# All 24 weight tiles of the second block's merged projection as plain 32-bit products

### Which function is being tuned?

```python
def hybrid_mixer(x, w_in, ...):
    p = x @ w_in                                   # (256 x 1024) @ (1024 x N_IN)
    s_z, s_xbc, s_dt, rw, gq, gk, gv, gg, ga = _split(p, IN_SPLITS_2)
    y_ssd = ssd_mixer(s_z, s_xbc, s_dt, ...)
    y_rwkv = rwkv7_mixer(rw, ...)
    y_gla = gla_mixer(gq, gk, gv, gg, ga, ...)
    y = jnp.concatenate([y_ssd, y_rwkv, y_gla], axis=-1)
    return y @ w_out
```

### What was edited?

One constant goes from 12 to 24. It is the number of leading units that are taken as plain products, so no unit is split any more.

```diff
 N_UNITS = 24
-N_PLAIN = 12
+N_PLAIN = 24
 UNIT_SIZES = [DT * P] * 18 + [DT * N_TOKM // 2] * 2 + [DT * P] * 4
```

### Where does the old version spend its time?

One profiled execution on the slowest core, in us unless ns is written; L12 is line 12 of the kernel. 1 busy time (PEld: TensorE's weight loads), 2 busy tenths in 40 slices (PEclk: granted clock), 3 DMA queues, 4 the chain that ended last, 5 costly groups with the idle time before them and its releaser, 6 DMA issues. The chain is left out here.

```text
span 2021.8 us, 38457 instructions
## 1 busy us (share of the span) xinstructions
PE 1891.1 (94%) x16400; PEld 1330.3 (66%) x16410; DVE 806.9 (40%) x1647; ACT 615.9 (30%) x1177; POOL 53.1 (3%) x58
## 2 busy tenths in 40 slices
PE   7999998899997998899999999889898999999996
PEld 6889998889996887744444444378775444344433
DVE  5756666756664566411111111154733111111112
ACT  4554444554444432211111111143313111111112
POOL 0500000400000000000000000000000000000000
PEclk9999999999999999999999999999999999999998
DMA  7245554245541335599999999633339999999991
GB/s 277 99 137 186 186 188 162 84 146 188 186 148 61 95 102 209 224 396 426 428 426 425 427 427 427 267 121 107 109 143 398 429 426 427 425 426 427 427 426 74
DMA packets 54144, 540.41 MB, mean 267 GB/s; under 512 B 8624, under 2 KB 9552, under 8 KB 16464
## 3 DMA queue, kind: packets, MB, share of 16 engines
q1 hardware_dynamic: 53968, 537.83, 66.4%
HBM read 536.76 MB, written 1.05 MB: 266 GB/s over the span
## 5 line engine op out<-in xcount | busy, mean ns | idle before, releaser
L2766 PE MATMUL experts_psG<-places_gu,experts_xc 128*64 128x512 f32 x1344 | 298.3, 595 | 5.1 <-DMA places_gu<-in_moe_up 5.1
L438 DVE TENSOR_TENSOR ring_low<-ring_raw,ring_high 128x1024 fp32r<-128x1024 f32 x180 | 224.2, 1248 | 154.2 <-ACT ring_high L432 154.0
L432 ACT ACTIVATE ring_high<-ring_raw 128x1024 fp32r<-128x1024 f32 x180 | 189.1, 1054 | 156.1 <-PE ffn_ps L555 91.3
L2766 PEld LDWEIGHTS experts_psG<-places_gu,experts_xc 128*64 128x64 f32 x1344 | 97.6, 137 | 198.6 <-issue 188.7
L2696 DVE SCALAR_TENSOR_TENSOR experts_yc_low<-experts_psD,experts_slot_gate,experts_yc_high 128x512 fp32r<-128x512 f32 x64 | 48.0, 751 | 387.7 <-ACT experts_yc_high L2730 387.7
L553 PE MATMUL ffn_ps<-first_x_high,ring_high 128*128 128x256 f32 x704 | 198.5, 282 | 0.0
L555 PE MATMUL ffn_ps<-first_x_high,ring_low 128*128 128x256 f32 x704 | 198.1, 281 | 0.0
L554 PE MATMUL ffn_ps<-first_x_low,ring_high 128*128 128x256 f32 x704 | 197.4, 280 | 0.0
L2686 DVE TENSOR_TENSOR experts_sig<-experts_sig,experts_psG 128x256 f32<-128x256 f32 x64 | 27.0, 421 | 368.7 <-ACT experts_sig L2718 368.7
L2766 PE MATMUL experts_psG<-weights_gu,experts_xc 128*64 128x512 f32 x704 | 161.6, 611 | 10.0 <-issue 7.5
L2718 ACT ACTIVATE experts_sig<-experts_psG 128x256 f32<-128x256 f32 x64 | 24.5, 383 | 422.1 <-PE experts_psG L2766 422.1
(11 more groups left out here) (508 smaller groups left out, 3352.8 us busy)
## 6 DMA issues: line engine op xcount, KB each, us to landing
ring_raw<-in_w SPq DMA_DIRECT2D x90, 1024.0 KB, 4.9
places_gu<-in_moe_gate SPq DMA_DIRECT2D x42, 2048.0 KB, 25.6
places_gu<-in_moe_up SPq DMA_DIRECT2D x42, 2048.0 KB, 27.1
places_d<-in_moe_down SPq DMA_DIRECT2D x32, 2048.0 KB, 27.4
weights_gu<-in_moe_gate SPq DMA_DIRECT2D x22, 2048.0 KB, 23.9
weights_gu<-in_moe_up SPq DMA_DIRECT2D x22, 2048.0 KB, 25.5
weights_d<-in_moe_down SPq DMA_DIRECT2D x16, 2048.0 KB, 24.8
experts_d_more<-in_moe_down SPq DMA_DIRECT2D x16, 2048.0 KB, 24.0
```

Of the source, the lines that this page charges most:

```text
L432: act.activation(self.high[:, n % AHEAD], self.raw_half(n), ACT.Copy).then_inc(self.rounded, 1)
L438: dve.tensor_tensor(self.low[:, n % AHEAD], self.raw_half(n), self.high[:, n % AHEAD], ALU.subtract)\
L2766: ins = pe.matmul(out, xc[:, kk], wgu[gu[0]][:, kk, :, j * S:(j + 1) * S], start=kk == 0, stop=kk == DT - 1)
```

### How fast was the old version?

| | before |
|---|---|
| median of 3 runs | 2027.16 us |
| profiled execution: its time | 2023.08 us |
| profiled execution: its span | 2021.8 us |
| instructions | 38457 |
| TensorE (PE) busy | 1891.1 us, 94% |
| weight load (PEld) busy | 1330.3 us, 66% |
| VectorE (DVE) busy | 806.9 us, 40% |
| ScalarE (ACT) busy | 615.9 us, 30% |
| HBM traffic over the span | 266 GB/s |

### What happened to the run time?

About level: a run takes 0.25% more time than it did.

| | before | after |
|---|---|---|
| median of 15 runs | 2026.37 us | 2030.25 us |
| ratio to before, 95% interval | | 1.0025 [1.0015, 1.0035] |
| profiled span | 2021.8 us | 2026.3 us |
| instructions | 38457 | 37993 |
| TensorE busy | 1891.1 us | 1901.1 us |

The account below looks back on a forecast made before the run. TensorE was taken to set the pace: 11.5 us added for plain products less 3.6 us of returned waits is 7.9 us, so 2027.16 + 7.9, about 2035 us, between 2029.5 and 2041 us.

Parts of the forecast that it names:

- TensorE sets the pace of the stage: In the changed stage, from 702 us to the last unit, TensorE idles only for waits of 2.2, 1.1 and 0.7 us.
- the split work ran beside it: 24 roundings on ScalarE and 24 subtractions on VectorE, 1.225 us each, mostly ran beside TensorE; removing that part gives nothing.
- The price of a unit: On TensorE a plain unit takes 3.54 us, a split one 3.06 us; 24 x 0.48 = 11.5 us added.
- The short waits: TensorE's waits for VectorE's state update (1.1 us) and a ScalarE copy (0.7 us) go, 1.8 us a layer.
- only 3.6 us come back in all: Over both layers, only the 1.1 and 0.7 us waits of TensorE return, 3.6 us, set against 11.5 us added.
- way to no slowdown: Shorter instruction stream removes the 2.2 us issue wait, activation subtractions free the mixer: about 2026 us; chance within 0.2% 0.20.
- The other half of that way to no slowdown: Two activation subtractions, 2 x 1.225 us a layer, had held the mixer's chain unseen by busy time; 4.9 us back.
- The sum: Whole kernel: 11.5 us added on TensorE less 3.6 us of waits, 7.9 us, so about 2035 us.
- No new wait on weight buffers: Buffers are held until TensorE has used them; with four and units of 3.5 us, no new wait.

### Why was the prediction right, and which terms were off?

**Outcome.** About 2035 us, slower by 7.9 us, was forecast; the kernel went from 2026.37 to 2030.25 us, ratio 1.0025 [1.0015, 1.0035]. The direction and the main mechanism held, and the time lies at the low end of the stated 2029.5 to 2041 us. That it lies inside is in part luck: the price of the products was put 2.2 us too low, and what comes back about 6.7 us too low, and the two errors partly cancel. The main cause is TensorE's price for the products: one plain 32-bit product of 256 columns takes 0.43 us (two records, 0.216 us apart), the three rounded products that it replaces 0.36 us. With the split work kept on the other engines but unread, the kernel took 2030.33 us, the same as the change. With the old products and two weight loads held back it took 2020.48 us. The stretch from unit 12 to the next stage was 56.3 us with plain and 50.9 and 51.1 us with split products in these two kernels, which differ in the products, in the number of weight buffers and in the times of loads, and have no issue wait in either. Two layers of that are 10.6 us; the kernel before was slowed by 6.65 us of waits and half clock that went with the change, and so the loss measured is smaller.

The Trainium skill, page "FP8 and Floating Point Precision", section "TensorE Precision Notes", says that a true 32-bit product takes four passes through the array, and the reduced form reads 32-bit values cut to fewer bits. The trace agrees with the order: 0.43 to 0.36 us is 1.2. Four to three would be 1.33; that takes a reduced product as one pass, which the section does not say.

**That TensorE sets the pace of the stage, and that the split work ran beside it: right.** VectorE and ScalarE lost 10.3 and 8.6 us in the first layer's stretch, and putting that work back lengthened the stretch by only 0.3 us.

**The price of a unit, 0.48 us more as a plain one: right in kind, too low in size.** The stretch after the change is 56.01 us, and 50.88 and 51.10 us with split products and two weight loads held back; the difference of 10.04 us over two layers, with the 3.7 us of short waits that went, makes 13.7 us for 24 units, 0.57 us each. The error was to compare two units in unlike surroundings: unit 11 took 3.54 us as a plain one, but unit 14 takes 3.65 us as a plain one against 3.06 us as a split one. Unit 14 follows small products of the recurrence, and there the first record of either form is followed 0.1 us later than usual (0.32 against 0.216 us plain, 0.22 against 0.12 us split); unit 11 follows wide products and has no such loss, so only the split figure held it. Halves of units between steps of the recurrence differ by half as much: 1.93 us plain, 1.64 us split.

**The short waits, 1.1 and 0.7 us a layer, come back: right in size, half right in reason.** Both are gone after the change. TensorE arriving later is the main reason; that the other two engines arrive earlier matters little, since with their work put back only 0.2 us of waiting returned.

**That only 3.6 us come back in all: too little, and the largest error.** The 2.2 us issue wait went too (1.5 us in the second layer), and so did a stretch at half clock behind it: 721.05 to 724.80 us had a granted clock of 0.54. Together they cost the kernel before 6.65 us, which is what holding back two loads gave back in its stretches, with every matmul kept. The prediction had this wait only in its way to no slowdown, and put it down to a shorter instruction stream. What the runs show is the order of the loads: with two loads held back the wait went though the stream was as long as before, and with a burst it came back though the stream was the short one. In the kernel before, the loads up to tile 15 waited until TensorE was through with the unit whose buffer they take, and those from tile 16 on only until that unit was split, in one queue; at the change from one to the other four tiles of 0.5 MB left at once, the transfer engines were full for about 5 us, and TensorE stood idle behind them. With plain units only, each load waits for TensorE and no such burst forms. Sending four tiles together in the kernel after brought a wait of 1.2 and 1.3 us back, 1.5 and 1.6 us of stretch. That the delayed thing is TensorE's code is inferred: the wait has no releaser but "issue", and in each of the four waits a code packet starts as the burst ends and TensorE goes on 2.2 to 2.4 us later. The other half of that way to no slowdown, that the subtractions for the activations held the mixer's chain, did not hold: the first layer's stage took 78.0 us up to unit 12 before, after, and with those subtractions put back.

The Trainium skill, page "Runtime: NRT & Kernel Launch", section "Instruction fetch mechanics", says that an engine's code comes in blocks of 16 KB, 256 instructions, through a DMA queue that its sequencer drives, and that this is mostly hidden. The packets here have that size. If the issue waits are waits for code, it was not hidden here: they were 1.2 to 2.2 us a layer.

**The sum.** In the stretches: +10.04 us from the products net of the short waits, -6.65 us from the burst that no longer forms, together the 3.39 us that the two traces differ by. The rest of the 4.5 us between the two spans lies outside the stretches, mostly between the two (1.2 us), where kernels whose code there differs little also took 628.6 to 631.9 us; no run here shows a cause for it.

**No new wait on weight buffers: right.** No wait of TensorE for a weight transfer is in the trace after.

### What carries over to other kernels?

Where TensorE sets the pace, splitting an operand for three rounded products can be cheaper than one plain 32-bit product, even though it costs two other engines tens of microseconds: compare the starts of whole units in the place where they will run, not the count of products or the work that goes away. When the rule that frees buffers changes in the middle of a stream, look for loads that leave together at the seam; an "issue" wait right behind a few microseconds of full transfer engines is a hint of that, and delaying two loads was worth 6.65 us in the stretches here (ratio 0.9969). A change that happens to remove such a wait hides part of its own price: the same plain products cost 10 us against a kernel without the burst, and 3 to 5 us against the one with it.

### What did the runs show of the hardware?

- A matmul of 32-bit operands shows as two records with starts 0.216 us apart for 256 columns; rounded ones are one record each and start 0.12 us apart. The printed duration, 0.38 and 0.28 us, shows neither.
- Bursts of weight loads made TensorE wait: about 2 MB at some 400 GB/s were followed by issue waits of 2.2 and 1.5 us with split products and 1.2 and 1.3 us with plain ones. That its code came late behind them is inferred.
- Behind the 2.2 us wait the granted clock fell to the 1.2 GHz level (0.54 over 3.75 us), and nearly doubled the cost of four steps, 0.64 us in place of 0.36 us. Behind the 1.5 us wait it fell too (0.53 over 3.66 us); behind the 1.2 and 1.3 us waits it stayed at 1.00.
